# Half of an output projection by Strassen's seven products

### Which function is being tuned?

```python
        mixed = jnp.concatenate([out_a, out_b], axis=-1)
        x = x + jnp.einsum('bsc,cd->bsd', mixed, w_out)   # (512 x 2048) @ (2048 x 2048)

    return rms_norm(x, final_norm_w)
```

### What does the change do?

Columns 1024 to 2048 of the projection are computed as one 2 x 2 block product in Strassen's form. The left operand's quadrants are even and odd token tiles (two each, `q`) by even and odd 128-row slices of the contraction; the right operand's are the same slices by two halves of 512 columns. Seven products of quadrant sums stand in for eight. Three of them run over 8 visits (v = 0 to 7, 18 matmuls each) and four over 8 more (v = 8 to 15, 24 matmuls each). Each visit reads 4 pieces of 128 x 512 (`w_pairs[v]`, 1 MB) into one of two raw buffers; VectorE sums pieces in place, ScalarE makes high parts, VectorE low parts. `t_hi` and `t_lo` have two buffers. Sums of the left operand (`unit_sums`, `pair_sums`) are made and split by VectorE and ScalarE during the second block. The finished products are added to, or subtracted from, `y` by VectorE. The final gain is loaded in four parts, rows are finished in the order of tiles 1, 0, 3, 2, and the last tile is no longer halved.

The core of the diff:

```diff
-CHUNKS = WO0 + 32
+CHUNKS = WO0 + 16
+VISITS, PART = 16, 512
+TILES_DONE = (1, 0, 3, 2)
...
+            sp.wait_ge(w_lo_ready, WO0 + 16)
+            sp.dma_start(t_raw[1][:, :, :], w_pairs[1, :, :, :]).then_inc(t_landed[1], 16)
+            for v in range(2, VISITS):
+                sp.wait_ge(t_low[0], v - 1)
+                sp.wait_ge(t_low[1], v - 1)
+                sp.dma_start(t_raw[v % 2][:, :, :], w_pairs[v, :, :, :]).then_inc(t_landed[v % 2], 16)
...
+        def part_slots(v, g):
+            return slice(0, 2) if g == 1 else slice(3, 4) if v < 8 else slice(2, 4)
...
+            def part_high(v, g):
+
+                if g == 0 and v < 8:
+                    act.wait_ge(t_landed[v % 2], 16 * (v // 2) + 16)
+                else:
+                    act.wait_ge(t_summed, v + 1 if v < 8 else 2 * v - 6 - (g == 1))
...
+                s = part_slots(v, g)
+                act.activation(t_hi[v % 2][:, s, :], t_raw[v % 2][:, s, :], ACT.Copy).then_inc(t_high, 1)
...
+            for v in range(2, VISITS):
+                part_high(v, 0)
+                part_high(v, 1)
...
+            def part_sums(v):
+
+                raw = t_raw[v % 2]
+                dve.wait_ge(t_landed[v % 2], 16 * (v // 2) + 16)
+                dve.tensor_tensor(raw[:, 0:2, :], raw[:, 0:2, :], raw[:, 2:4, :], ALU.subtract if v < 8 else ALU.add).then_inc(t_summed, 1)
+                if v >= 8:
+                    dve.wait_ge(t_summed, 2 * v - 7)
+                    dve.tensor_tensor(raw[:, 2, :], raw[:, 2, :], raw[:, 3, :], ALU.add).then_inc(t_summed, 1)
+
+            def part_low(v, g):
+                dve.wait_ge(t_high, 2 * v + g + 1)
+                s = part_slots(v, g)
+                dve.tensor_tensor(t_lo[v % 2][:, s, :], t_raw[v % 2][:, s, :], t_hi[v % 2][:, s, :].bitcast(F32), ALU.subtract).then_inc(t_low[g], 1)
...
+            for t in range(TOK):
+                residual(1, t)
+            pair_sums(7)
+            part_low(1, 0)
+            pair_low(7)
+            part_sums(2)
+            part_low(1, 1)
+            for v in range(2, 9):
+                part_low(v, 0)
+                part_sums(v + 1)
+                part_low(v, 1)
+
+            dve.wait_ge(y_landed, 32)
+            for q in range(2):
+                add(2 * q + 1, 2, 4 + q, q + 1)
+                add(2 * q + 1, 3, 4 + q, q + 1, op=ALU.subtract)
+            for q in range(2):
+                add(2 * q, 3, 6 + q, q + 3)
+            for q in range(2):
+                add(2 * q + 1, 2, q, q + 5, 2 * q + 1)
+            part_low(9, 0)
+            part_low(9, 1)
+            part_sums(10)
+            for v in range(10, VISITS):
+                part_low(v, 0)
+                if v < VISITS - 1:
+                    part_sums(v + 1)
+                part_low(v, 1)
...
+            for v in range(8):
+                pe.wait_ge(t_low[0], v + 1)
+                pe.wait_ge(u_low, v + 1)
...
+                for q in range(2):
+                    ins = m(v, q, 4, s2(v, q), 3, v == 0)
...
+                pe.wait_ge(t_low[1], v + 1)
...
+                for q in range(2):
+                    ins = m(v, q, 6, s_kept(v, q, 0, 0), 0, v == 0)
...
+                for q in range(2):
+                    ins = m(v, q, 0, s_kept(v, q, 1, 1), 1, v == 0)
...
+            for q in range(2):
+                pe.wait_ge(t_low[0], 15)
+                m1(14, q)
+                pe.wait_ge(t_low[0], 16)
+                m1(15, q).then_inc(m_done, 1)
+                pe.wait_ge(t_low[1], 16)
+                pe.wait_ge(p_low, 8)
+                m6(14, q)
+                m6(15, q).then_inc(m_done, 1)
+                m5(14, q)
+                m5(15, q).then_inc(m_done, 1)
+                m7(14, q)
+                m7(15, q).then_inc(m_done, 1)
```

More of the change, by code:

```diff
@@ L135, in build @@
         mixed = at("mixed", [P, MIX_TILES, SEQ], F32, r_mixed)
-        w_raw = at("w_raw", [P, RAW, CE], F32, region(RAW * CE * 4))
-        w_hi = at("w_hi", [P, HL, CE], F32R, region(HL * CE * 4))
-        w_lo = at("w_lo", [P, HL, CE], F32R, region(HL * CE * 4))
+        r_raw, r_hi, r_lo = region(RAW * CE * 4), region(HL * CE * 4), region(HL * CE * 4)
+        w_raw = at("w_raw", [P, RAW, CE], F32, r_raw)
+        w_hi = at("w_hi", [P, HL, CE], F32R, r_hi)
+        w_lo = at("w_lo", [P, HL, CE], F32R, r_lo)
+        t_raw = [at("t_raw0", [P, 4, PART], F32, r_x + 56 * KB), at("t_raw1", [P, 4, PART], F32, r_raw)]
+        t_hi = [at(f"t_hi{par}", [P, 4, PART], F32R, r_hi + 8 * KB * (1 - par)) for par in range(2)]
+        t_lo = [at(f"t_lo{par}", [P, 4, PART], F32R, r_lo + 8 * KB * (1 - par)) for par in range(2)]
         gain = at("gain", [P, 38], F32, region(48 * 4))
@@ L213, in build @@
         y = at("y", [P, TOK, D_MODEL], F32, r4)
-        junk = at("junk", [P, SEQ], F32, r4 + 32 * KB)
-        y_gained = at("y_gained", [P, SEQ], F32, r4 + 34 * KB)
-        fin_t = at("fin_t", [P, 4], F32, region(16))
+        junk = at("junk", [P, SEQ], F32, r_ident)
+        u_sum = [at(f"u_sum{n}", [P, 3, 256], F32, r4 + 4 * KB + 8 * KB * n) for n in range(2)]
+        p_sum = at("p_sum", [P, 2, 2, 2, P], F32, r4 + 32 * KB)
+        u_at = [(r_rstd, r_rstd + 3 * KB), (r_rstd + 6 * KB, r_rstd + 9 * KB), (r_kr, r_kr + 3 * KB)]
+        u_at += [(r_mixed + 6 * KB * n, r_mixed + 6 * KB * n + 3 * KB) for n in range(4)] + [(r_mixed + 24 * KB, r_kr + 6 * KB)]
+        u_hi = [at(f"u_hi{j}", [P, 3, 256], F32R, o) for j, (o, _) in enumerate(u_at)]
+        u_lo = [at(f"u_lo{j}", [P, 3, 256], F32R, o) for j, (_, o) in enumerate(u_at)]
+        fw = [at(f"fw{n}", [P, SEQ], F32, o) for n, o in enumerate((r_ckv + 6 * KB, r_mixed + 28 * KB, r_mixed + 30 * KB, r4 + 32 * KB))]
         low_scores = at("low_scores", [P, P], F32, region(512))
-        HALF = SEQ // 2
         assert place[0] <= nc.sbuf_usable_end, place[0]
@@ L281, in _ @@
                         .then_inc(w_landed[s], 16)
-            for t in range(TOK - 1):
-                sp.wait_ge(o_scaled_act, t + 1)
+            sp.wait_ge(w_lo_ready, WO0 + 16)
[4 more added lines that the diff above has]
+                sp.dma_start(t_raw[v % 2][:, :, :], w_pairs[v, :, :, :]).then_inc(t_landed[v % 2], 16)
+            for n, t in enumerate(TILES_DONE):
+                sp.wait_ge(o_scaled_act, n + 1)
                 sp.dma_start(out[0, P * t:P * t + P, 0:CE], y[:, t, 0:CE]).then_inc(stored, 16)
-                sp.wait_ge(o_scaled, t + 1)
+                sp.wait_ge(o_scaled, n + 1)
                 sp.dma_start(out[0, P * t:P * t + P, CE:], y[:, t, CE:]).then_inc(stored, 16)
[L288 to L294, removed]
+            sp.wait_ge(stored, 16 * 2 * TOK)
         @block.gpsimd
@@ L362, in _, with gained @@
                         low_part(PB0 + c, PB0 + c)
-            head = WO0 + 8
-            for c in range(WO0 + 4 + AHEAD, head):
+            def gained(t, n):
+                cols = slice(SEQ * n, SEQ * n + SEQ)
+                pool.tensor_tensor(y[:, t, cols], y[:, t, cols], fw[n][:, :], ALU.mult).then_inc(o_gained, 1)
+            for c in range(WO0 + 4 + AHEAD, WO0 + 16):
                 low_part(c, c)
[L366 to L375, removed]
+                if c == WO0 + 12:
+                    pool.wait_ge(fw_landed, 16)
+                    for t in range(TOK):
+                        pool.wait_ge(o_squared, t + 2)
+                        gained(t, 0)
+            pool.wait_ge(fws_landed, 48)
+            for t in range(TOK):
+                pool.wait_ge(o_squared, 4 + t + 2)
+                gained(t, 1)
+            for q in range(2):
+                pool.wait_ge(o_squared, 8 + q + 2)
+                gained(2 * q + 1, 2)
+            for q in range(2):
+                pool.wait_ge(o_squared, 11 + 3 * q + 2)
+                gained(2 * q, 3)
         @block.scalar
@@ L645, in _, with residual_in @@
-            act.sem_inc(o_squared, 1)
[L646 to L661, removed]
+            def residual_in(n, landed):
+                act.dma_start(y[:, :, SEQ * n:SEQ * n + SEQ], x_nat[0, :, SEQ * n:SEQ * n + SEQ].rearrange("(t p) d -> p t d", p=P)).then_inc(landed, 16)
@@ new lines, in _, with square @@
+            residual_in(0, y0_landed)
+            act.dma_start(t_raw[0][:, :, :], w_pairs[0, :, :, :]).then_inc(t_landed[0], 16)
+            residual_in(1, y1_landed)
+            act.dma_start(fw[0][:, :], final_w[:, 0:SEQ]).then_inc(fw_landed, 16)
+            mixed_high(7)
+            def square(t, n, i):
+                act.wait_ge(o_squared, i + 1)
+                act.activation(junk[:, :], y[:, t, SEQ * n:SEQ * n + SEQ], ACT.Square, accum_out=sumsq[:, t, n:n + 1]).then_inc(o_squared, 1)
@@ new lines, in unit_high, with pair_high @@
+            def unit_high(j):
+                act.wait_ge(u_summed, 3 * j + 3)
+                act.activation(u_hi[j][:, :, :], u_sum[j % 2][:, :, :], ACT.Copy).then_inc(u_high, 1)
+            def pair_high(j):
+                act.wait_ge(p_summed, 2 * j + 2)
```

(290 more changed lines are left out.)

56 lines of the change are left out of this document (23 added, 33 removed).

### What did one profiled run look like?

How to read it: one execution, slowest core, us unless ns; L and a number is a source line. 1 busy time by engine, 2 the same in 40 slices (tenths; PEclk the granted TensorE clock), 3 DMA queues, 4 the chain that set the end, 5 groups by cost and what they waited for, 6 DMA issues and landing times.

```text
span 671.7 us, 8933 instructions
## 1 busy us (share of the span) xinstructions
PE 664.6 (99%) x3187; PEld 559.0 (83%) x3187; DVE 332.3 (49%) x602; ACT 309.1 (46%) x593; POOL 306.7 (46%) x148
## 2 busy tenths in 40 slices
PE   9999999999999999999999999999999999999996
PEld 8888888888888888888888888888888888888885
DVE  6858132889684544654635668777651100101014
ACT  6833231311343753664564566867854321312234
POOL 0044443454244433433532526747866584474730
PEclk9999999999999999999999999999999999999999
DMA  8732322232222222212212313212024733222215
GB/s 298 274 115 91 108 94 95 83 105 95 94 94 95 79 79 95 94 63 95 95 63 94 126 44 118 71 53 96 32 92 174 281 123 114 94 94 95 93 45 237
DMA packets 22021, 73.54 MB, mean 109 GB/s; under 512 B 2400, under 2 KB 2656, under 8 KB 21856
## 3 DMA queue, kind: packets, MB, share of 16 engines
q1 hardware_dynamic: 18288, 65.81, 28.8%
q10 hardware_dynamic: 3696, 7.23, 2.9%
HBM read 68.83 MB, written 4.19 MB: 109 GB/s over the span
## 4 chain that ended last, share of the span: by engine, by line
PE 99%; ACT 0%; issue 0%; DVE 0%
PE bank L1149 30%; PE bank L1152 30%; PE bank L1153 30%; PE bank L1414 1%; PE bank L1293 1%; PE bank L1303 1%; PE bank L1179 1%; PE bank L1400 1%; PE bank L1401 1%; PE bank L1316 1%; PE bank L1315 1%; PE bank L1169 1%; PE bank L1172 1%; PE bank L1205 0%; PE bank L1212 0%; PE bank L1217 0%
## 5 line engine op out<-in xcount | busy, mean ns | idle before, releaser
L301 POOL TENSOR_TENSOR w_lo<-w_raw,w_hi 128x1024 fp32r<-128x1024 f32 x100 | 243.1, 2437 | 309.0 <-ACT w_hi L385 308.9
L385 ACT ACTIVATE w_hi<-w_raw 128x1024 fp32r<-128x1024 f32 x109 | 115.1, 1056 | 204.1 <-PE bank L1149 174.2
L1149 PE MATMUL bank<-x_hi,w_hi 128*128 128x512 f32 x496 | 193.7, 391 | 0.0
L1152 PE MATMUL bank<-x_hi,w_lo 128*128 128x512 f32 x496 | 193.3, 390 | 0.0
L1153 PE MATMUL bank<-x_lo,w_hi 128*128 128x512 f32 x496 | 193.2, 390 | 0.0
L1153 PEld LDWEIGHTS bank<-x_lo,w_hi 128*128 128x128 f32 x496 | 93.1, 188 | 19.7
L1149 PEld LDWEIGHTS bank<-x_hi,w_hi 128*128 128x128 f32 x496 | 93.2, 188 | 18.8 <-DVE mixed L947 0.2
L1152 PEld LDWEIGHTS bank<-x_hi,w_lo 128*128 128x128 f32 x496 | 93.2, 188 | 18.1
L1149 PE MATMUL bank<-w_hi,mx_hi 128*128 128x512 f32 (+1 forms) x260 | 100.9, 388 | 0.0
L1153 PE MATMUL bank<-w_lo,mx_hi 128*128 128x512 f32 (+1 forms) x260 | 100.4, 386 | 0.0
L1152 PE MATMUL bank<-w_hi,mx_lo 128*128 128x512 f32 (+1 forms) x260 | 100.4, 386 | 0.0
(11 more groups left out here) (236 smaller groups left out, 933.2 us busy)
## 6 DMA issues: line engine op xcount, KB each, us to landing
w_raw<-w_stream SPq DMA_DIRECT2D x109, 512.0 KB, 3.3
y<-x_nat ACTq DMA_DIRECT2D x4, 1024.0 KB, 9.5
out<-y SPq DMA_DIRECT2D x6, 512.0 KB, 3.4
xs<-x_t SPq DMA_DIRECT2D x4, 512.0 KB, 5.2
mixed<-x_t SPq DMA_DIRECT2D x4, 512.0 KB, 5.2
fw<-final_w ACTq DMA_DIRECT2D x1, 1024.0 KB, 16.0
out<-y SPq DMA_DIRECT2D x3, 256.0 KB, 2.4
xs<-w_stream SPq DMA_DIRECT2D x1, 512.0 KB, 3.4
```

The costliest lines, as they stand in the source:

```text
L301: pool.tensor_tensor(w_lo[:, s % HL, :], w_raw[:, s % RAW, :], w_hi[:, s % HL, :].bitcast(F32), ALU.subtract)\
L385: act.activation(w_hi[:, s % HL, :], w_raw[:, s % RAW, :], ACT.Copy).then_inc(w_hi_ready, 1)
L1149: ins = pe.matmul(dst, ah, bh, start=start, stop=False)
L1152: pe.matmul(dst, al, bh, start=False, stop=False)
```

### How long did it take before?

| | us |
|---|---|
| measured time, median of 3 runs | 673.66 |
| lowest and highest run | 673.65, 673.66 |
| span of the profiled execution | 671.7 |
| TensorE matmul busy | 664.6 (99% of the span) |
| VectorE busy | 332.3 |
| ScalarE busy | 309.1 |
| GpSimd busy | 306.7 |
| mean granted TensorE clock | 0.998 of full speed |

### What happened to the run time?

Slower: a run takes 6.7% more time than it did.

The kernel got slower: 718.41 us (median of 4 runs, 716.37 to 721.25) against 673.65 us before, a ratio of 1.067 with a 95% interval of 1.064 to 1.069. That is 44.8 us more, with 48 matmuls fewer. The profiled execution took 716.37 us, its span is 714.6 us (before 671.7).

The account below looks back on a forecast made before the run. TensorE bounds the projection before; after, VectorE's order makes transfers serial and TensorE waits. TensorE ends 118 us after the second block, not 87.4: 30.6 + 2 for the tail, about 32 us over 673.7; predicted 705 us, range 689 to 720.

Parts of the forecast that it names:

- 48 matmuls fewer are worth 10.9 us: Last two blocks of the output projection: 336 matmuls in place of 384, 48 x 227 ns = 10.9 us off TensorE.
- A round of 7.2 us in visits 0 to 7 and 8.0 us behind them: Feed of the visits: serial transfer, sum, low part and handovers take 7.2 us, later about 8.0, against 4.1 and 5.4 of matmuls.
- 4.6 forecast: Each visit's 1 MB transfer in the feed: about 3.3 + 1.3 = 4.6 us, an estimate.
- The last low part 108 us after the second block: End of the feed: after the serial rounds and eight sums into y (5.6 us), VectorE's last low part falls near 108 us.
- 42 more matmuls in 9.5 us: TensorE behind the last low part: 42 matmuls left, 9.5 us, ending 118 us after the second block, before 87.4.
- A tail of 8 us: Behind TensorE's end: adding, squaring, scaling and storing grow from 6 to 8 us.
- The likeliest case: Whole kernel: serial transfers make it about 32 us slower, 705 us, range 689 to 720; slower was given 92%.

### Why was the prediction right, and where its sizes were off?

The main cause is shown: VectorE handles its work in program order, and there the low part of visit v stands behind the sum of visit v+1, which waits for transfer v+1; the buffer for transfer v+2 comes free only with that low part. So from visit 3 on no two transfers of 1 MB overlap, and TensorE, with 12.5% fewer matmuls in these columns, stands waiting. With the low part put before the sum, and nothing else changed, the kernel took 688.8 us in place of 718.4: this order alone cost 29.6 of the 44.8 us lost.

- *48 matmuls fewer are worth 10.9 us.* TensorE did have 48 matmuls less, but the saving could not be seen: it waited 36.1 us after the second block, and its busy time even rose from 664.6 to 665.7 us, as some matmuls ran at a lower clock.
- *A round of 7.2 us in visits 0 to 7 and 8.0 us behind them.* The sums followed each other after 7.3 us and after 7.9 us. Its parts held too: the transfer 4.8 us (4.6 forecast), each pass of VectorE 1.2 us. When only half of each piece set was loaded, so that a transfer took 3.7 us, the kernel took 704.2 us; eleven transfers on its chain were 12.5 us shorter in all, and its span 12.6 us.
- *The last low part 108 us after the second block.* It ended at 691.65 us, 113.3 us after it. This term was too small by 5.3 us, in three places on the chain: the first transfer sent during the visits took 7.1 us beside the residual and gain loads (with these moved behind it, it still took 6.2); the two low parts behind the sum of visit 3 took 2.9 us in place of 1.8; the two sums of visit 11 took 3.8 us in place of 1.9. Both slow stretches of VectorE lie beside multiplications on GpSimd.
- *42 more matmuls in 9.5 us.* They took 11.2 us from that low part on. After a wait of 5.4 us the first nine matmuls, three of them just ahead of these 42, ran about 0.43 us apart in place of 0.227, 1.9 us more: TensorE's clock at its lower level, a price the forecast did not have.
- *A tail of 8 us.* It took 11.8 us, and this is the second term that was mis-sized. In the kernel before, the last 512 columns of the last tile were cut in two and prepared ahead. Now VectorE is still busy with four adds from 702.7 to 705.7 us when TensorE ends at 702.9, ScalarE then scales the row before (1.15 us) ahead of its last two squares, and only then come the sum, the root, the scaling and the store. In the chain that ended last (the second of the last two adds, the two squares, the sum):

```profile
704.99 0.69 DVE y L1234
...
706.84 0.71 ACT junk L681 x2
...
707.64 0.73 ACT junk L681 x2
...
708.39 0.17 DVE fin L1315
```

The likeliest case was put at 705 us; its own terms add up to 673.7 + 32.6 = 706.3. In the profiled execution the chain was 10.3 us longer than these terms (6.5 us to TensorE's end, 3.8 us behind it), and the median of the runs is 2 us above that execution.

Of the 15.7 us that stay with the low part first, the rows say this much: the tail accounts for 5.2 us; from the second block to TensorE's end 98.3 us passed against 87.4 before, made up of 76.2 us of matmuls at full rate, 13.2 us of waits, and about 9 us of matmuls at the lower clock or slow to start after a wait. By their spacing about 6 of these 9 us lie in three stretches at the lower clock (from 597, 624 and 663 us). Even so TensorE is on the chain that ended last only from 663.2 us on; before that it is still the feed, and from 629.9 us to the last transfer on the chain it runs sum, ScalarE's high part and low parts in one row, 5.35 us a visit where GpSimd does not lengthen it, against 5.4 us of matmuls. No run takes the feed, the clock or the tail away, so the shares stay argued. Moving the residual and gain loads later did not lower the time (689.6 us against 688.8), so it does not hang on where these loads stand. With the serial order the same move took the kernel from 718.4 to 722.2 us.

### What carries over to other kernels?

Two buffers do not make two transfers overlap. Write down the ring of waits through each engine's program order: if the step that frees a buffer stands behind a step that waits for the next transfer, the period is transfer plus both steps, and it is this period, not busy time, that has to be set against the matmuls. A change that takes 11 us of matmuls away and puts a feed through transfers, VectorE and ScalarE in their place is worth only what that period leaves. The waits can also bring TensorE's clock down; that costs time where TensorE ends the chain, here the 1.9 us behind the last wait.

### What did the hardware show that was not expected?

*VectorE beside GpSimd.* In the changed kernel a sum takes 1.23 us for 1024 elements and 0.69 us for 512; beside gain multiplications on GpSimd it is otherwise (timeline of both engines, here beside two of them):

```profile
652.52 3.52 POOL L393 TENSOR_TENSOR y<-y,fw 128x512 f32<-128x512 f32 x2 [57.76 <-ACT junk L681]
...
652.80 2.09 DVE L1213 TENSOR_TENSOR t_raw<-t_raw 128x1024 f32<-128x1024 f32 x1 [0.66 <-DMA t_raw<-w_pairs]
654.92 1.66 DVE L1216 TENSOR_TENSOR t_raw<-t_raw 128x512 f32<-128x512 f32 x1
```

They take 0.9 and 1.0 us more. The two multiplications, 1.76 us each in the merged row, are not alike: by the timeline in narrower windows the first takes 1.29 us, as they do in the tail (1.30), and the second 2.27 us from 653.76 us. So each engine in turn is held up: the sum that starts inside the first multiplication ends 1.1 us after it, the second multiplication ends 1.1 us after that sum, and the second sum 0.55 us after that multiplication. It was the same around the sum of visit 3:

```profile
592.41 1.23 DVE L1213 TENSOR_TENSOR t_raw<-t_raw 128x1024 f32<-128x1024 f32 x1 [3.60 <-DMA t_raw<-w_pairs]
593.55 2.90 DVE L1221 TENSOR_TENSOR t_lo<-t_raw,t_hi 128x1024 fp32r<-128x1024 f32 x2
```

This sum started 0.04 us ahead of a multiplication and took its usual time; that multiplication took 2.32 us and the low part behind it 2.30 us. The Trainium skill, "SBUF — State Buffer", section "Who interferes with whom", has a VectorE instruction with two SBUF inputs contend with a GpSimd instruction that reads SBUF, and by it the one that comes second blocks; the trace agrees, as the one that started first kept its usual 1.2 to 1.3 us and the one behind it took 0.9 to 1.1 us more.

*The clock of TensorE.* In the changed kernel the granted clock is 0.50 from 690 to 694 us, behind a wait of 5.4 us, and 0.94 in the four us after. In the timeline the spacing goes from 0.43 to 0.22 us:

```profile
693.72 0.63 PE L1344 MATMUL bank<-t_hi,mx_lo 128*128 128x512 f32 x1
694.14 0.55 PE L1345 MATMUL bank<-t_lo,mx_hi 128*128 128x512 f32 x1
694.53 0.39 PE L1341 MATMUL bank<-t_hi,u_hi 128*128 128x512 f32 x1
694.75 0.39 PE L1344 MATMUL bank<-t_hi,u_lo 128*128 128x512 f32 x1
```

These are the levels of 1.2 and 2.4 GHz. The Trainium skill, "TensorE: Matmul & The Clock Gate", in Part 1, says that the throttled state is the default and that activity releases it; this trace agrees, with 0.43 us a matmul after the longest wait and 0.23 us once nine matmuls had run.

Not only the longest waits are followed by the lower clock. From 602 to 626 us the granted clock was 1.00 through waits of 2.9 and 3.0 us, but behind one more of 2.9 us it fell, a microsecond into the matmuls (timeline, and the row of 626 to 634 us with a granted clock of 0.79):

```profile
625.12 0.50 PE L1341 MATMUL bank<-t_hi,mx_hi 128*128 128x512 f32 x1 [2.94 <-DVE t_lo L1221]
...
626.54 0.63 PE L1345 MATMUL bank<-t_lo,mx_hi 128*128 128x512 f32 x1
626.96 0.63 PE L1341 MATMUL bank<-t_hi,mx_hi 128*128 128x512 f32 x1
...
626.00:634.00 8.00, 6.04 (x20) 0.79 0.36 131
```

There are five such stretches between 578 and 703 us (from 596, 626, 642, 667 and 691 us), about 9 us more in all than at full rate.

*Size of a transfer.* 512 KB of weights landed in 3.3 us as one run of 4 KB for each partition in the weight stream, in 3.7 us as half of the 8 KB runs of `w_pairs`, and 1 MB in 4.8 us: by the last two, about 2.6 us (3.7 - 1.1, an estimate) does not shrink with the size.
